# Tokens gathered already turned, a layer's end flagged by tile, and a final norm in halves on three engines

### What does this kernel compute?

```python
def hier_moe(u, w_group, b_group, w_router, b_router, w_gate, w_up, w_down):
    ...
    glog = (uf @ w_group).astype(jnp.float32) + b_group.astype(jnp.float32)
    gprob = jax.nn.softmax(glog, axis=-1)
    g_sel = jnp.argmax(glog, axis=-1)
    ...
    top_p, top_i = lax.top_k(jax.nn.softmax(elog_g, axis=-1), EXPERT_TOPK)
    ...
    def chunk(args):
        xc, cc = args
        h = jax.nn.silu(jnp.einsum('nd,edf->nef', xc, w_gate)) * jnp.einsum('nd,edf->nef', xc, w_up)
        h = h * cc[..., None].astype(h.dtype)
        return jnp.einsum('nef,efd->nd', h, w_down)

def reference(x, ...):
    h = x
    for layer in range(DEPTH):
        u = rms_norm(h, norm_mix[layer])
        h = h + (even_mixer(...) if layer % 2 == 0 else odd_mixer(...))
        u = rms_norm(h, norm_ffn[layer])
        h = h + hier_moe(u, ...)
    return rms_norm(h, norm_final)
```

### What does the change do?

- Gather: `sel` becomes the moving operand and 128-column pieces of `u` the stationary one, so that the tokens arrive turned. The copies to `xt` and the transposes fall away, and each tile's `sel` is signalled by itself.
- Split lots: an expert's `stack` matmul follows the next expert's matmuls; `part` has two buffers in `scratch`, and `ys` moves there too.
- Router: the group logits' difference moves behind `members`, two marks are folded into their neighbours, and the counts for the rounds get a bank and a signal of their own.
- Layer's end: a flag for tile 0 (`tile0_added`), one for all, and in layer 1 one for the left halves (`left_added`).
- Final norm: left halves squared on ScalarE, multiplied by the gain row on GpSimd and scaled on ScalarE; right halves squared on ScalarE and VectorE and scaled on VectorE; tile 1 is stored in two pieces. The gain row is loaded earlier, into `uT`.

```diff
@@ -286,15 +287,14 @@
         rows = area(9, 3 * T + BLK, [2, BLK])[0:HEADS, :, :]
         hot = area(9, 3 * T + 3 * BLK, [BLK])[0:BUCKETS, :]
         kv_weights = area(9, 3 * T + 4 * BLK, [1024])
-        gfinal = area(OUT[0], 0, [D])
+        gfinal = view(uT, D, [D])
 
         junk = view(scratch, 0, [D])
-        xt = view(scratch, 0, [D])
         rt = view(scratch, 0, [16, TT, EXPERTS])
         xg = view(uT, 0, [KD, P])
-        ys = view(uT, D, [2, HALF])
+        ys = view(scratch, 0, [2, HALF])
         diag, rstd_row = sel, wT[:, 0, :]
-        part = [view(uT, D + e * HALF, [HALF]) if e < 2 else view(scratch, (e - 2) * HALF, [HALF]) for e in range(LOT)]
+        part = [view(scratch, (e % 2) * HALF, [HALF]) for e in range(LOT)]
         sil, hs = silhs[:, 0, :], silhs[:, 1, :]
         oT = view(u, 0, [KD, T])
...
@@ -462,7 +460,7 @@
                 for hf in range(2):
                     B.taken(eng, ("rest", i // 2, 2 * tt + hf))
             else:
-                eng.wait_ge(sem("experts_added"), i // 2)
+                eng.wait_ge(sem("experts_added" if tt else "tile0_added"), i // 2)
 
         def is_sb(l, n):
...
             for g in some:
-                if g == 0:
-                    act_tokens(act, q, it0)
...
+                    if e >= 2:
+                        act.wait_ge(sem("stacked"), split_lots(q, g) * LOT + e - 1)
                     nc.scalar.activation(part[e], bank[4 + e][:, :], ACT.Copy).then_inc(sem("part_ready"), 1)
-                act.wait_ge(sem("summed"), split_lots(q, g) + 1)
+                act.wait_ge(sem("stacked"), (split_lots(q, g) + 1) * LOT)
             else:
                 q.up_done(act, g, it)
             nc.scalar.activation(sil, bank[0][:, 0:FE], ACT.Silu).then_inc(q.silu_ready, 1)
-            if g + 1 < LOTS:
-                act_tokens(act, q, it + 1)
+            if by_column(q, g) and q.l == DEPTH - 1:
+                nc.scalar.activation(st[:, 6:7], st[:, 8:9], ACT.Sqrt)
             act.wait_ge(q.y_done, it + 1)
             nc.scalar.activation(ys[:, 0, :], bank[4][:, :], ACT.Copy).then_inc(q.y0_ready, 1)
...
@@ -565,31 +554,38 @@
                 return best[:, :, i]
 
             step(dve, V.tensor_reduce(col(0), G, AX.X, ALU.max))
-            V.tensor_tensor(rt[:, 1, :, 0:NG], G, wide(col(0), NG), ALU.subtract).then_inc(sem("glog_ready"), 1)
...
                 step(dve, V.tensor_reduce(col(1), tmp, AX.X, ALU.max))
-                step(dve, V.tensor_tensor(mark, tmp, wide(col(1), n_), ALU.is_equal))
-
-            first_max(G, 0, c("first4"), NG, rt[:, 2, :, 0:NG], rt[:, 3, :, 0:NG])
-            step(dve, V.tensor_scalar(rt[:, 2, :, 0:NG], rt[:, 3, :, 0:NG], 1.0, -NEG, ALU.subtract, ALU.mult))
-
-            step(dve, V.tensor_tensor(rt[:, 4, :, :].rearrange("p t (g e) -> p t g e", g=NG),
-                                      E.rearrange("p t (g e) -> p t g e", g=NG),
...
+
+            first_max(G, 0, c("first4"), NG, rt[:, 2, :, 0:NG])
+            step(dve, V.tensor_tensor(rt[:, 3, :, 0:NG], rt[:, 2, :, 0:NG], wide(col(1), NG), ALU.is_lt))
+
+            for tt in range(TT):
+                ins = V.scalar_tensor_tensor(out=rt[:, 4, tt, :].rearrange("p (g e) -> p g e", g=NG),
+                                             in0=rt[:, 3, tt, 0:NG].unsqueeze(2).broadcast_to([P, NG, PER_GROUP]),
+                                             scalar=NEG, in1=E[:, tt, :].rearrange("p (g e) -> p g e", g=NG),
+                                             op0=ALU.mult, op1=ALU.add)
+            step(dve, ins)
...
-            V.tensor_tensor(mem[:, :, :], rt[:, 6, :, :], rt[:, 7, :, :], ALU.add).then_inc(sem("members"), 1)
-            V.tensor_tensor(st[:, 10:12], col(3), col(2), ALU.subtract).then_inc(sem("gap_ready"), 1)
+            first_max(rt[:, 4, :, :], 3, c("first32"), EXPERTS, rt[:, 5, :, :])
+            for tt in range(TT):
+                ins = V.scalar_tensor_tensor(out=mem[:, tt, :], in0=rt[:, 5, tt, :], scalar=best[:, tt, 1:2],
+                                             in1=rt[:, 6, tt, :], op0=ALU.is_equal, op1=ALU.add)
+            ins.then_inc(sem("members"), 1)
+            V.tensor_tensor(rt[:, 1, :, 0:NG], G, wide(col(0), NG), ALU.subtract).then_inc(sem("logs_ready"), 1)
+            V.tensor_tensor(st[:, 10:12], col(3), col(2), ALU.subtract).then_inc(sem("logs_ready"), 1)
+            step(dve, V.tensor_tensor(rt[:, 7, :, :], rt[:, 5, :, :], wide(col(1), EXPERTS), ALU.is_equal))
 
 
...
@@ -614,14 +610,15 @@
             src = B.read(dve, ("rank", l))
             for i in range(2):
                 ins = marked(rank, i, lambda tt: src[:, tt * EXPERTS:(tt + 1) * EXPERTS])
-            step(dve, ins)
-
-        def count_rounds(dve, V, l, step):
-
-            src = B.read(dve, ("rank", l))
-            ins = V.tensor_reduce(st[:, 14:15], src[:, TT * EXPERTS:(TT + 1) * EXPERTS], AX.X, ALU.max)
             B.release(ins, ("rank", l))
             B.taken(dve, ("rank", l))
+
+        def count_rounds(dve, V, l, step):
+
+            src = B.read(dve, ("count", l))
+            ins = V.tensor_reduce(st[:, 14:15], src[:, 0:EXPERTS], AX.X, ALU.max)
+            B.release(ins, ("count", l))
...
-            ins.then_inc(q.sel_step, 1)
-            dve.wait_ge(q.sel_step, n * 2 + 1)
-            for tt in range(TT):
-                ins = V.scalar_tensor_tensor(out=sel[:, tt, :], in0=c("iota"), scalar=cur[:, tt, 1:2],
-                                             in1=sel[:, tt, :], op0=ALU.is_equal, op1=ALU.add)
-            ins.then_inc(q.sel_built, 1)
+                V.tensor_scalar(sel[:, tt, :], c("iota"), cur[:, tt, 0:1], None, ALU.is_equal).then_inc(q.sel_step, 1)
+                dve.wait_ge(q.sel_step, n * 3 + tt + 1)
+                V.scalar_tensor_tensor(out=sel[:, tt, :], in0=c("iota"), scalar=cur[:, tt, 1:2],
+                                       in1=sel[:, tt, :], op0=ALU.is_equal, op1=ALU.add).then_inc(q.sel_built, 1)
             for tt in range(TT):
                 for i in range(2):
                     ins = V.tensor_scalar(wsel[:, 2 * tt + i, :], c("iota"), cur[:, tt, i:i + 1],
@@ -671,12 +665,7 @@
...
@@ -690,25 +679,22 @@
             if not late:
                 weights_turned()
             for hf in range(2):
-                dve.wait_ge(q.x_moved, it * 4 + (hf + 3))
+                dve.wait_ge(q.x_moved, it * 2 + (hf + 1))
                 ks = slice(4 * hf, 4 * hf + 4)
                 V.tensor_tensor(xg[:, ks, :], bank[2 + hf][:, :].rearrange("p (k s) -> p k s", k=4),
                                 gain[:, ks].unsqueeze(2).broadcast_to([P, 4, P]), ALU.mult).then_inc(q.x_ready, 1)
             if late:
...
-                if g + 1 < LOTS:
-                    dve_tokens(dve, V, q, it + 1)
                 dve.wait_ge(q.hs_turned, it + 1)
                 V.tensor_copy(hT[:, :, :], bank[1][:, 0:2 * P].rearrange("p (j s) -> p j s", j=2))\
                  .then_inc(q.h_ready, 1)
@@ -730,6 +716,9 @@
                         dst = h[:, tt, a:b]
                         V.tensor_tensor(dst, dst, sums(tt, a)[:, 0:b - a], ALU.add)\
                          .then_inc(q.added, 1)
+                    if ending and g == LOTS - 1 and i == 0:
+                        dve.wait_ge(q.added, it * 4 + 2 * q.pieces + 2)
+                        V.memset(flags[:, 0:1], 0.0).then_inc(sem("left_added"), 1)
...
@@ -742,12 +731,13 @@
 
         def pe_tokens(pe, q, it):
 
-            pe.wait_ge(q.sel_built, it + 1)
-            for hf in range(2):
-                for tt in range(TT):
-                    ins = mm_(bank[2 + hf][:, :], sel[:, tt, :], u[:, tt, hf * HALF:(hf + 1) * HALF],
-                              tt == 0, tt == TT - 1)
-                ins.then_inc(q.x_moved, 1)
+            for tt in range(TT):
+                pe.wait_ge(q.sel_built, it * 2 + (tt + 1))
+                for k in range(KD):
+                    ins = mm_(bank[2 + k // 4][:, (k % 4) * P:(k % 4 + 1) * P], u[:, tt, k * P:(k + 1) * P],
+                              sel[:, tt, :], tt == 0 and k % 4 == 0, tt == TT - 1, skip_group_check=True)
+                    if tt and k % 4 == 3:
+                        ins.then_inc(q.x_moved, 1)
 
         def pe_turn_weights(pe, q, it):
...
-        def pe_turn_tokens(pe, q, it):
-
-            for hf in range(2):
-                pe.wait_ge((q.xt0_ready, q.xt1_ready)[hf], it + 1)
-                for k in range(4):
-                    ins = nc.tensor.transpose(bank[2 + hf][:, k * P:(k + 1) * P],
-                                              xt[:, (4 * hf + k) * P:(4 * hf + k + 1) * P], ident)
-                ins.then_inc(q.x_moved, 1)
-
         def pe_split_experts(pe, q, g, it):
+
+            def stacked(e):
+                pe.wait_ge(sem("part_ready"), split_lots(q, g) * LOT + e + 1)
+                mm_(bank[0][e * SLOTS:(e + 1) * SLOTS, :], c("stack"), part[e], True, True)\
+                    .then_inc(sem("stacked"), 1)
 
             for e in range(LOT):
```

(170 more changed lines are left out.)

7 lines of the change are left out of this document (removed).

### What does the profiler show before the change?

One profiled execution on the slowest core, in us unless ns is written; L12 is line 12 of the kernel. 1 busy time (PEld: TensorE's weight loads), 2 busy tenths in 40 slices (PEclk: granted clock), 3 DMA queues, 4 the chain that ended last, 5 costly groups with the idle time before them and its releaser, 6 DMA issues.

```text
span 699.0 us, 8505 instructions
## 1 busy us (share of the span) xinstructions
PE 614.0 (88%) x3398; PEld 320.4 (46%) x3398; DVE 257.8 (37%) x748; ACT 129.1 (18%) x304; POOL 13.7 (2%) x16
## 2 busy tenths in 40 slices
PE   8999899999985958797999999999999885685974
PEld 7887547344331313233875874457433331231412
DVE  2546725444413314032202525326434440413214
ACT  2045515200000000012103323323200000000012
POOL 1320000000000000000000000000000000000000
PEclk9999999999997979799999999999999997987998
DMA  9997169899999999999994123288899999999993
GB/s 344 420 383 246 49 262 425 328 421 421 421 420 422 421 421 421 419 414 387 409 398 177 57 77 146 84 361 360 347 421 420 421 421 421 421 421 416 420 394 140
DMA packets 38850, 240.76 MB, mean 344 GB/s; under 512 B 4144, under 2 KB 8736, under 8 KB 13584
## 3 DMA queue, kind: packets, MB, share of 16 engines
q1 hardware_dynamic: 36480, 233.04, 81.8%
q0 software_dynamic: 1792, 6.62, 2.7%
q10 hardware_dynamic: 528, 0.44, 0.2%
HBM read 239.01 MB, written 4.51 MB: 348 GB/s over the span
## 4 chain that ended last, share of the span: by engine, by line
PE 57%; DMA 21%; SPq 14%; DVE 4%; issue 1%; ACT 1%; DVEq 0%; ACTq 0%
PE bank L1454 31%; PE bank L741 22%; DMA ring<-in_up 19%; SPq L913 9%; SPq L919 2%; SPq L898 2%; DMA ring<-in_down 1%; SPq L902 1%; PE bank L1465 1%; PE bank L738 1%; PE bank L765 1%; DMA h<-in_x 1%; PE bank L1645 1%; DVE h L731 0%; PE bank L1647 0%
## 5 line engine op out<-in xcount | busy, mean ns | idle before, releaser
L741 PE MATMUL bank<-ring,uT 128*32 128x512 f32 x1024 | 130.4, 662 | 60.7 <-DMA ring<-in_up 60.6
L741 PEld LDWEIGHTS bank<-ring,uT 128*32 128x32 f32 x1024 | 35.5, 120 | 150.3 <-issue 148.7
L1454 PE MATMUL bank<-uT,ring 128*128 128x256 f32 x400 | 89.7, 381 | 0.1
L1454 PEld LDWEIGHTS bank<-uT,ring 128*128 128x128 f32 x400 | 75.0, 190 | 11.7 <-issue 1.2
L709 DVE TENSOR_TENSOR silhs<-silhs,bank 128x256 f32<-128x256 f32 x16 | 6.7, 421 | 187.1 <-ACT silhs L539 187.1
L741 PE MATMUL bank<-uT,wT 128*128 128x512 f32 (+1 forms) x136 | 63.1, 588 | 0.2
L741 PE MATMUL bank<-ring,hT 128*32 128x512 f32 (+1 forms) x544 | 58.9, 570 | 1.8 <-DVE hT L713 1.0
L741 PE MATMUL bank<-u,sel 128*128 128x512 f32 x128 | 59.1, 605 | 1.3 <-DVE sel L664 1.3
L1454 PE MATMUL bank<-ring,u 128*128 128x512 f32 x128 | 57.8, 599 | 0.0
L731 DVE TENSOR_TENSOR h<-h,bank 128x512 f32<-128x512 f32 (+1 forms) x68 | 44.6, 657 | 17.7 <-PE bank L741 17.6
L539 ACT ACTIVATE silhs<-bank 128x256 f32<-128x256 f32 x16 | 6.2, 384 | 215.7 <-PE bank L741 215.7
(11 more groups left out here) (163 smaller groups left out, 554.5 us busy)
## 6 DMA issues: line engine op xcount, KB each, us to landing
ring<-in_gate SPq DMA_DIRECT2D x64, 1024.0 KB, 24.3
ring<-in_up SPq DMA_DIRECT2D x64, 1024.0 KB, 26.1
ring<-in_down SPq DMA_DIRECT2D x56, 1024.0 KB, 20.6
ring<-in_stream SPq DMA_DIRECT2D x12, 2048.0 KB, 22.3
ring<-in_down SPq DMA_DIRECT2D x8, 512.0 KB, 20.1
ring<-in_down SPq DMA_DIRECT2D x16, 256.0 KB, 7.4
bias_rows<-short_rows POOLq DMA_DIRECT2D x2, 1536.0 KB, 27.8
ring<-bias_rows POOLq DMA_DIRECT2D x2, 1024.0 KB, 15.5
```

Of the source, the lines that this page charges most:

```text
L741: return nc.tensor.matmul(o, lhsT, rhs, start=start, stop=stop, **kw)
L1454: return carry(nc.tensor.matmul(o, lhsT, rhs, start=start, stop=stop, **kw))
```

### How long did it take before?

| | before |
|---|---|
| median of 3 runs | 700.86 us (700.15 to 702.74) |
| the profiled execution's own time | 700.81 us |
| its span in the profile | 699.0 us |
| TensorE busy | 614.0 us (88%) |
| VectorE busy | 257.8 us (37%) |
| ScalarE busy | 129.1 us (18%) |
| GpSimd busy | 13.7 us (2%) |
| read from HBM | 239.01 MB, 348 GB/s over the span |

### Faster or slower?

The edit saved 0.72% of the run time.

| | before | after |
|---|---|---|
| median | 701.09 us (700.15 to 702.74, 4 runs) | 695.53 us (694.84 to 698.69, 4 runs) |
| ratio of the times | | 0.9928, 95% interval 0.9903 to 0.9953 |
| the profiled execution's own time | 700.81 us | 698.69 us |
| its span | 699.0 us | 696.9 us |
| TensorE busy | 614.0 us | 605.8 us |

The change made the kernel faster by 0.7%, 5.0 us by the ratio (3.3 to 6.8). The direction and the range (692.0 to 697.3 us) held; the 6.9 us that the prediction's terms add up to lie just beyond the upper end of the interval.

What follows compares the result with a forecast made beforehand. The prediction took each MoE layer to be bound by its weight stream, restarted when the first expert gives its slot back. Its sum was 700.9 - 5.2 (both layers) - 0.2 - 1.5 = 694.0 us, range 692.0 to 697.3.

Steps and rivals of the forecast that it cites:

- The gather: Ahead of each layer's first expert: 32 short passes stay near 3.7 us, first expert 2.0 us earlier.
- second part: Behind the gather's passes, before the first expert: copy and transposes fall away, within the 2.0 us per layer.
- The router: Ahead of each layer's first expert: fewer steps and a rank handed over after two matmuls of four, 0.6 us.
- The flag by tile: At the head of layer 1's mixer: signalling by tile gives perhaps 0.2 us.
- The final norm: At the kernel's end: squares and scalings in halves, less one more root and handing over between engines, 1.5 us.
- That the weight stream bounds the layers: Inside each MoE layer: the stream restarts at the first expert's slot release; later lots' gathers and transposes give nothing.
- The two dangers that were named: GpSimd holds up VectorE's last additions; thirty-two passes run at 0.145 us each; with a costly extra store, about 701.5 us.

### Why the kernel became faster, and by less than its steps add up to

**The main cause** of the gain is that the first expert of each layer starts 1.65 us sooner, and with it the weight stream that had run dry and waits for that expert's slot. With the turned gather alone the time fell by 3.8 us (ratio 0.9946, 0.9920 to 0.9971). With eight dummy passes ahead of the first expert, which brought the stretch from selector to expert back from 4.61 to 6.28 us, the gain was gone (ratio 0.9997, 0.9978 to 1.0017). All else in the change is worth about 1 us together by the traces, nearly all of it at the very end.

**The gather** was put at 2.0 us per layer and gave 1.65. The mechanism was right: the passes take hardly longer (3.81 us for 32 where eight long ones took 3.67), the first selector comes sooner (the gather starts 0.82 us after the selectors are begun instead of 1.27, so 0.45 us of the forecast 0.5), and copy and transposes are gone. The term was a third of a microsecond too large in its second part. The gather goes tile by tile, so the first half of the tokens is only complete after 24 of the 32 passes, and the first multiplication by the gain started 2.95 us after the gather; from the gather's start to the first expert it is 3.79 us instead of 4.99, 1.20 less.

**The router**, put at 0.6 us per layer for fewer steps and a rank (each token's place within its expert) handed over after two matmuls of four, failed as a step. From the second tile's logits to the first selector it takes 7.16 us where it took 7.25. The marks of the chosen experts do come 0.28 us sooner (4.46 us after those logits instead of 4.74 in layer 0), but the steps that were moved behind them still stand ahead of the rank's reading on VectorE, which now starts 1.68 us after the marks instead of 1.46: one added mark alone takes 0.22 us, and in layer 1 the last product for the gates ends at 483.50 us, just before the rank is read at 483.54 without a wait. Before, VectorE waited there only 0.14 us for TensorE in layer 0, so a rank that is handed over sooner could give no more than that. That layer 1's router was 0.8 us shorter in the trace after than in the one before is the clock: in before TensorE was granted 1.2 GHz for 3.4 us there, and with the turned gather alone the unchanged router took 7.29 us in that layer.

**The flag by tile**, put at 0.2 us, gave 0.23 and lost 0.30: the transposes that now go tile by tile let the first projection start 2.45 us after the first transpose instead of 2.15. Two other kernels with the old order of the transposes show 2.15 us as well, and two others with the new order 2.45 and 2.46.

**The final norm** was put at 1.5 us and gave 0.83. The shorter squares and scalings did save what was counted: from the last addition to the last scaling 2.95 us (690.06 to 693.01) instead of 4.50 (691.32 to 695.82). What failed is the assumption that the end follows the last scaling. One megabyte has to be stored, which takes 2.73 to 2.85 us, and the engines start on it 0.85 us after the first store is issued; the second tile's scaling is over by then or shortly after, and runs in the shadow of the first tile's store. So only the way to the first store's bytes counts: 695.50 - 691.32 = 4.18 us before, 693.29 - 690.06 = 3.23 after, 0.95 less, of which 0.12 went back in a slightly slower store. With the whole norm put back the way from last addition to end was 0.83 us longer; with two stores instead of three it was 0.1 shorter. The Trainium skill, "DMA: Bandwidth & Descriptors", section "Anatomy of one DMA — SWDGE (gpsimd) path", splits a transfer into a fixed part of about 2.0 us and a part that grows with the bytes. These stores go by the queues of SyncE and ScalarE, and the trace has a smaller fixed part, 0.85 us from issue to first packet and 0.76 from the last packet to the end.

**That the weight stream bounds the layers**, so that the later lots' savings count for nothing, held: with the first expert held back by dummy passes the later lots kept all their savings and the gain was gone, and from the first expert's start to the last addition layer 1 takes 200.79 to 201.30 us in all five traces with the new gather, held back or not, and 202.38 in the one before, 1.66 of which are lost at 1.2 GHz near its end. The new order of the `stack` matmuls, for which nothing was counted, shows no gain either: 200.89 us in after, 200.98 with the gather alone and the old order. The two dangers that were named did not come true. GpSimd did not hold up VectorE, whose four last additions take 1.72 us with and without it; and the passes, feared at 0.145 us each, ran at 0.12.

**The sum.** By the traces: 2 x 1.65 for the gather, 2 x 0.1 for the router, -0.07 for flag and order, 0.83 for the end, 4.3 us. Measured were 5.0 (3.3 to 6.8), and 5.6 between the medians. The difference of under a microsecond stays open; the executions of one kernel lie further apart (3.9 us over the four of after, 6.8 over 23 of before), so that these times can't tell the small terms, which only the traces resolve. The forecast of 694.0 us lies 1.5 us below the measured 695.53. All four of its terms were too large, the router's by 1.0 us, the gather's and the norm's by 0.7 each, the flag's by 0.3. That the time still lies within 692.0 to 697.3 us rests on the gather, whose mechanism held, and on the width of the range; the router's 1.2 us stood in the sum and did not come.

### What carries over to other kernels?

Where a stream of loads bounds a stage and has run dry ahead of it, what counts is the path to the release of the first slot: look for it, and price the work beside it at nothing. When steps are moved on an engine, check that they do not land on the same path further down. An operand that is gathered by a matmul can be delivered turned by swapping the two operands' roles; here four times as many passes of a quarter of the length cost 4% more and saved a copy and a transpose from the path. At a kernel's end, reckon from the start of the first store and the bytes behind it, not from the last element computed.

### What was not expected of the hardware?

- 128 x 128 float32 passes that each bring their own weights ran at 3.81 us for 32, 0.12 us apiece, though one weight load lasts 0.19 us: the loads overlap one another as well as the passes.
- TensorE was granted 1.2 GHz in stretches that only partly repeat. Three longer ones in the middle of each layer, which began at 217 to 221, 247 to 251 and 278 to 282 us and at 573 to 582, 606 to 612 and 634 to 640 us, stand in all six traces. Others came in one trace and not in the next: at the end of layer 1 in before (675.9 to 679.3 us, after TensorE had waited 3.13 us for a load), at the end of layer 0 in after (319.2 to 322.6, after a wait of 2.33 us), and in layer 1's router in before (474.5 to 477.9), there after 4.5 us in which TensorE had been busy throughout. The one at 675.9 us made the way from the last expert's start to the down projection 7.29 us, where after took 5.63. Why the clock fell in the third case is not shown here.
- The stores' engines stood still for 0.85 us between the first store's issue and its first packet in three kernels of the four looked at and 0.86 in the other, whatever followed on the queue.
